# The falling product of a feed-forward layer as seven products of quadrants

### What does this kernel compute?

```python
# x (1, 2048, 1024) float32; D_FF = 2816
gate, up = jnp.split(h2 @ w_gate_up[l], 2, axis=-1)
f = (jax.nn.silu(gate) * up) @ w_down[l]        # (2048, 2816) @ (2816, 1024)
x = x + gt2 * rms_norm(f, g_post_ffn[l])
```

### Which lines change?

`w_down` and the activations of a chunk are seen as two by two quadrants: a quadrant of the activations is 256 tokens by 1408, one of `w_down` is 1408 by 512. Seven products (M1 to M7) of sums and differences of quadrants take the place of eight products of quadrants. A unit is one product at one k of eleven: six matmuls of 128x512. The 77 units run in three groups: M1, M2, M5, then M3, M6, then M4, M7. For each k GpSimd makes five sums of 128x512 (of `w_down`) and five of 128x256 (of activations); every unit has its operands split anew by ScalarE and VectorE, one 128x512 and one 128x256 each. A load brings the two or three quadrants of 128x512 that a group needs at one k, so quadrants are loaded 88 times per chunk, 256 KB each. At the ends of the groups ScalarE and VectorE combine the seven products into `down`, which then stands for `first_half` and `dbank` in the norm.

```diff
+KQ = KF // 2
+GROUPS = [("M1", "M2", "M5"), ("M3", "M6"), ("M4", "M7")]
+QUADS = [(11, 22), (12, 22, 11), (21, 11, 22)]
+B_TERMS = {"M1": (11, 22, 1), "M2": (11, None, 0), "M5": (22, None, 0), "M3": (12, 22, -1), "M6": (11, 12, 1),
+           "M4": (21, 11, -1), "M7": (21, 22, 1)}
+A_TERMS = {"M1": (11, 22, 1), "M2": (21, 22, 1), "M5": (11, 12, 1), "M3": (11, None, 0), "M6": (21, 11, -1),
+           "M4": (22, None, 0), "M7": (12, 22, -1)}
+UNITS = [(g, k, m) for g in range(3) for k in range(KQ) for m in GROUPS[g]]
+NU = len(UNITS)
+LOADS = 3 * KQ
+LOAD_SLOTS = 4
+ORDER = (2, 3, 0, 1)
+
+
+def load_of(u):
+    g, k, _ = UNITS[u]
+    return g * KQ + k
         x_lo, raw, row = ahead.x_lo, ahead.raw, ahead.row
-        a_hi = sb("a_hi", [P, KF, TOK], F32R)
-        a_lo = sb("a_lo", [P, KF, TOK], F32R)
+        a = sb("a", [P, KF, TOK])
+        a_hi = sb("a_hi", [P, 6, TOK // 2], F32R)
+        a_lo = sb("a_lo", [P, 6, TOK // 2], F32R)
+        b_hi = sb("b_hi", [P, 2, HALF], F32R)
+        b_lo = sb("b_lo", [P, 2, HALF], F32R)
+        quads = sb("quads", [P, LOAD_SLOTS, 3, HALF])
+        b_sum = sb("b_sum", [P, 3, HALF])
+        a_sum = sb("a_sum", [P, 3, TOK // 2])
...
-        first_half = sb("first_half", [P, TPC, HALF])
+        down = sb("down", [P, TPC, D])
...
+        banks = {"M1": dbank[0:2], "M2": dbank[2:4], "M5": (gbank[0], ubank[0]), "M3": (gbank[1], ubank[1]),
+                 "M6": dbank[2:4], "M4": (gbank[0], ubank[0]), "M7": dbank[0:2]}
...
+        def b_slot(u, whole, extra):
+
+            n = (u + 5) % 6
+            return whole[:, n // 2, n % 2 * HALF:(n % 2 + 1) * HALF] if n < 4 else extra[:, n - 4]
+
+        def b_source(u):
+            g, k, m = UNITS[u]
+            first, second, _ = B_TERMS[m]
+            if second is None:
+                return quads[:, load_of(u) % LOAD_SLOTS, QUADS[g].index(first)]
+            return b_sum[:, u % 3]
+
+        def a_quad(k, q):
+            return a[:, k + KQ * (q % 10 - 1), (q // 10 - 1) * (TOK // 2):q // 10 * (TOK // 2)]
+
+        def a_source(u):
+            g, k, m = UNITS[u]
+            first, second, _ = A_TERMS[m]
+            return a_quad(k, first) if second is None else a_sum[:, u % 3]
+
+        def quads_loaded(engine, c, u):
+            n = load_of(u)
+            slot = n % LOAD_SLOTS
+            engine.wait_ge(quads_in[slot], 16 * (c * loaded_total(slot) + loaded_count(n)))
...
-            def down_panel(c, n, s, m, half):
-                panel(c, UP + n, s, raw[:, s].rearrange("p (k n) -> p k n", n=HALF),
-                      wd[bass.ds(m, 1), :, :, half * HALF:(half + 1) * HALF].rearrange("a p k n -> p (a k) n"))
+            def load_quads(c, n):
+                if n >= LOAD_SLOTS:
+                    sp.wait_ge(unit_ready, 2 * (c * NU + last_unit(n - LOAD_SLOTS) + 1))
+                elif not isinstance(c, int) or c > 0:
+                    sp.wait_ge(unit_ready, 2 * c * NU)
+                g, k = divmod(n, KQ)
+                for i, q in enumerate(QUADS[g]):
+                    at = (k + KQ * (q // 10 - 1)) * P
+                    sp.dma_start(quads[:, n % LOAD_SLOTS, i], wd[at:at + P, (q % 10 - 1) * HALF:q % 10 * HALF]
+                                 ).then_inc(quads_in[n % LOAD_SLOTS], 16)
...
+                for n in range(LOAD_SLOTS):
+                    load_quads(c, n)
                 with sp.Fori(3, KF) as j:
                     up_pair(c, j)
-                with sp.Fori(0, DOWN // 2) as q:
-                    for s in range(2):
-                        down_panel(c, q * 2 + s, s, q * 2 + s, 0)
-                if not last:
-
-                    used(sp, c, UP - 1)
-                    load_x(c + 1)
-                down_panel(c, DOWN - 1, 0, DOWN - 1, 0)
-                down_panel(c, DOWN, 1, 0, 1)
-                with sp.Fori(0, DOWN // 2) as q:
-                    for s in range(2):
-                        down_panel(c, q * 2 + s + DOWN + 1, s, q * 2 + s + 1, 1)
-                if not last:
-                    up_pair(c + 1, 0)
+                for n in range(LOAD_SLOTS, LOADS):
+                    load_quads(c, n)
+                    if n == LOAD_SLOTS + 4 and not last:
+
+                        used(sp, c, UP - 1)
+                        load_x(c + 1)
+                    if n == LOAD_SLOTS + 8 and not last:
+                        up_pair(c + 1, 0)
                 for t in range(2):
...
+            def sums(c, u):
+                g, k, m = UNITS[u]
+                if u >= 3:
+                    pool.wait_ge(unit_ready, 2 * (c * NU + u - 2))
+                first, second, sign = B_TERMS[m]
+                if second is not None:
+                    quads_loaded(pool, c, u)
+                    at = [quads[:, load_of(u) % LOAD_SLOTS, QUADS[g].index(q)] for q in (first, second)]
+                    nc.gpsimd.tensor_tensor(b_sum[:, u % 3], at[0], at[1], ALU.add if sign > 0 else ALU.subtract
+                                            ).then_inc(b_summed, 1)
+                first, second, sign = A_TERMS[m]
+                if second is not None:
+                    if u < len(GROUPS[0]) * KQ:
+                        pool.wait_ge(act_made, c * KF + k + KQ + 3)
+                    nc.gpsimd.tensor_tensor(a_sum[:, u % 3], a_quad(k, first), a_quad(k, second),
+                                            ALU.add if sign > 0 else ALU.subtract).then_inc(a_summed, 1)
+
+            def chunk(c, first, last):
+                if not first:
+                    roots(c - 1)
+                for u in range(NU):
+                    sums(c, u)
+
+            chunks(pool, chunk)
...
-            def down_product(c, n, s, m, start, stop, refill=False):
-
-                pe.wait_ge(panel_ready, c * PANELS + UP + n + 1)
-                for i in range(2):
-                    wh, wl = p_hi[:, s, i * HALF:(i + 1) * HALF], p_lo[:, s, i * HALF:(i + 1) * HALF]
-                    for t in range(TPC):
-                        if refill and i == 0:
-
-                            pe.wait_ge(half_copied, c * TPC + t + 1)
-                        ah = a_hi[:, m * 2 + i, t * P:(t + 1) * P]
-                        al = a_lo[:, m * 2 + i, t * P:(t + 1) * P]
-                        begin, end = start and i == 0, stop and i == 1
-                        nc.tensor.matmul(dbank[t][:], ah, wh, start=begin, stop=False)
-                        nc.tensor.matmul(dbank[t][:], ah, wl, start=False, stop=False)
-                        mm = nc.tensor.matmul(dbank[t][:], al, wh, start=False, stop=end)
-                mm.then_inc(panel_used, 1)
...
+            def unit_product(c, u):
+                g, k, m = UNITS[u]
+
+                pe.wait_ge(unit_ready, 2 * (c * NU + u + 1))
+                if k == 0 and m == "M5":
+
+                    pe.wait_ge(act_made, c * KF + KF + 1)
+                if k == 0 and m == "M3":
+
+                    pe.wait_ge(act_made, c * KF + KF + 2)
+                if k == 0 and m == "M6":
+
+                    pe.wait_ge(vector_drained, c * 16 + 2)
+                    pe.wait_ge(scalar_drained, c * 4 + 2)
+                if k == 0 and m == "M4":
+
+                    pe.wait_ge(vector_drained, c * 16 + 4)
+                    pe.wait_ge(scalar_drained, c * 4 + 4)
+                bh, bl = b_slot(u, p_hi, b_hi), b_slot(u, p_lo, b_lo)
+                for t in range(2):
+                    ah, al = a_hi[:, u % 6, t * P:(t + 1) * P], a_lo[:, u % 6, t * P:(t + 1) * P]
+                    bank = banks[m][t]
+                    nc.tensor.matmul(bank[:], ah, bh, start=(k == 0), stop=False)
+                    nc.tensor.matmul(bank[:], ah, bl, start=False, stop=False)
+                    mm = nc.tensor.matmul(bank[:], al, bh, start=False, stop=(k == KQ - 1))
+                mm.then_inc(unit_used, 1)
...
-                for n in range(2 * DOWN):
-                    m = n % DOWN
-                    if n == DOWN - 1:
-
-                        pe.wait_ge(act_ready, (c + 1) * KF + 2)
-                    if last and n == 2 * DOWN - 1:
-                        last_product(c, n, n % 2, m)
-                    else:
-                        down_product(c, n, n % 2, m, m == 0, m == DOWN - 1, refill=(n == DOWN))
+                    pe.wait_ge(vector_drained, c * 16)
+                for u in range(NU):
+                    unit_product(c, u)
...
+            def unit_high_part(c, u):
+                g, k, m = UNITS[u]
+                if u >= 6:
+
+                    unit_done(act, c, u - 6)
+                elif 1 <= u <= 4:
+
+                    used(act, c, UP - 2 + (u - 1) // 2)
+                if B_TERMS[m][1] is None:
+                    quads_loaded(act, c, u)
+                else:
+                    act.wait_ge(b_summed, c * sums_before(B_TERMS, NU) + sums_before(B_TERMS, u + 1))
+                nc.scalar.activation(b_slot(u, p_hi, b_hi), b_source(u), ACT.Copy).then_inc(unit_high, 1)
+                if A_TERMS[m][1] is not None:
```

(244 more changed lines are left out.)

28 lines of the change are left out of this document (11 added, 17 removed).

### Where does the old version spend its time?

The page is one execution under the profiler, slowest core; times in us unless marked ns, Lnnn a source line. Parts: engine busy times, 40 slices in busy tenths (PEclk is TensorE's granted clock), DMA queues, the critical chain, the costliest instruction groups (busy, mean ns, idle before and its releaser), DMA issues. The chain is left out here.

```text
span 3232.2 us, 42237 instructions
## 1 busy us (share of the span) xinstructions
PE 2889.3 (89%) x14392; PEld 2338.4 (72%) x14392; DVE 1691.8 (52%) x3092; ACT 1571.3 (49%) x3006; POOL 323.3 (10%) x1001
## 2 busy tenths in 40 slices
PE   6578888788878888689897999999999999999998
PEld 2456666666666667578786888878888788888887
DVE  2246777677868878745454444244433544254433
ACT  0457777778787786875433222232223222232222
POOL 0112222212121120110111000000000000000000
PEclk8787889899989889789998999999999999999999
DMA  5000000000000000121356333343333433343333
GB/s 212 7 24 14 24 14 14 14 14 14 14 4 14 12 27 35 66 102 63 121 175 195 93 97 96 124 144 97 95 123 107 130 97 97 122 144 97 97 98 118
DMA packets 286883, 254.86 MB, mean 79 GB/s; under 512 B 8684, under 2 KB 238616, under 8 KB 286616
## 3 DMA queue, kind: packets, MB, share of 16 engines
q1 hardware_dynamic: 282584, 236.32, 23.6%
q10 hardware_dynamic: 4160, 16.78, 1.4%
HBM read 219.50 MB, written 33.57 MB: 78 GB/s over the span
## 5 line engine op out<-in xcount | busy, mean ns | idle before, releaser
L2104 ACT ACTIVATE p_hi<-raw 128x1024 fp32r<-128x1024 f32 x264 | 279.5, 1059 | 669.4 <-PE ubank L2038 339.0
L2183 DVE TENSOR_TENSOR p_lo<-raw,p_hi 128x1024 fp32r<-128x1024 f32 x264 | 323.5, 1225 | 404.8 <-ACT p_hi L2104 404.8
L1231 ACT ACTIVATE signs<-score,pick 128x512 int8<-128x512 f32 (+6 forms) x224 | 304.8, 1361 | 42.0 <-POOL pick L743 28.5
L1209 ACT ACTIVATE logit<-tbank 128x512 f32<-128x512 f32 (+3 forms) x448 | 215.1, 487 | 211.9 <-PE tbank L962 208.8
L1381 DVE TENSOR_SCALAR_CACHE_REDUCE above<-score,cand 128x384 uint8<-128x384 f32 (+6 forms) x224 | 315.8, 1410 | 3.7
L962 PE MATMUL tbank<-ident,logit 128*128 128x128 f32 x1336 | 249.3, 300 | 69.1 <-ACT logit L1199 61.4
L978 PE MATMUL obank<-vb,logit 128*128 128x64 f32 x2176 | 298.3, 282 | 0.0
L978 PEld LDWEIGHTS obank<-vb,logit 128*128 128x128 f32 x2176 | 292.0, 207 | 0.0
L2036 PE MATMUL gbank<-x_hi,p_hi 128*128 128x512 f32 x704 | 276.5, 393 | 14.8 <-DVE p_lo L2183 14.8
L847 PE MATMUL work<-w_in,h_T 128*128 128x512 f32 (+1 forms) x768 | 283.2, 516 | 0.7 <-ACT h_T L1040 0.7
L2037 PE MATMUL gbank<-keys,p_hi 128*128 128x512 f32 x704 | 275.9, 392 | 0.0
(11 more groups left out here) (236 smaller groups left out, 5143.3 us busy)
## 6 DMA issues: line engine op xcount, KB each, us to landing
raw<-in_w_gate_up SPq DMA_DIRECT2D x176, 512.0 KB, 3.8
raw<-in_w_down SPq DMA_DIRECT2D x88, 512.0 KB, 3.7
w_in<-in_w_ada ACTq DMA_DIRECT2D x4, 4096.0 KB, 13.1
wada<-in_w_ada SPq DMA_DIRECT2D x4, 2048.0 KB, 15.5
row<-in_x SPq DMA_DIRECT2D x16, 512.0 KB, 3.9
mixT<-oT SPq DMA_DIRECT2D x32, 256.0 KB, 2.3
x_rows<-in_x SPq DMA_DIRECT2D x16, 512.0 KB, 4.7
x<-x_rows SPq DMA_DIRECT2D x16, 512.0 KB, 3.1
```

What stands on the lines that cost most here:

```text
L1231: nc.scalar.activation(signs[:, 0:L], score[:, b % 2, 0:L], ACT.Sign, scale=-1.0, bias=pick[:].bitcast(F32), accum_out=less_more[:]).then_ ...
L2104: nc.scalar.activation(p_hi[:, s], raw[:, s], ACT.Copy).then_inc(panel_high, 1)
L2183: nc.vector.tensor_tensor(p_lo[:, s], raw[:, s], p_hi[:, s].bitcast(F32), ALU.subtract).then_inc(panel_ready, 1)
```

### What were the times without the change?

| | |
|---|---|
| measured time, median of 3 | 3232.58 us |
| profiled execution, its own time | 3233.96 us |
| span of the profile | 3232.2 us |
| mean granted TensorE clock | 0.929 |
| TensorE busy | 2889.3 us (89%) |
| VectorE busy | 1691.8 us (52%) |
| ScalarE busy | 1571.3 us (49%) |
| GpSimd busy | 323.3 us (10%) |
| HBM read, written | 219.50 MB, 33.57 MB |

### What did the forecast say?

The prediction took TensorE as the falling half's bound before, and GpSimd as pacing the second and third groups after. Per chunk -15 + 15 + 5, plus 4 at the end, made +24 us: 3257 us, range 3212 to 3300.

### Did it help?

Slower: a run takes 5.9% more time than it did.

The changed kernel took 3422.72 us in the median (3421.29 to 3423.95, four runs) beside 3233.38 us for the kernel before: a ratio of 1.0586, interval 1.0568 to 1.0605, 189 us slower. The prediction had 3257 us and a range from 3212 to 3300.

The account below looks back on a forecast made before the run.

Parts of the forecast that it names:

- What TensorE gives back: Falling half: 66 of 528 matmuls a chunk go, 15.0 us, 60 us in four chunks, if other engines keep up.
- ScalarE and VectorE both fit, near 1.05 us a unit: Falling half: each engine's two operations per unit take near 1.05 us, under TensorE's 1.37, with little room.
- GpSimd sets the pace at 3.2 to 3.6 us a step: Second and third groups: GpSimd's two long and one short sums per k outlast TensorE's 2.74 us for two units.
- The term of 10 to 19 us lost per chunk: Second and third groups: 22 steps at GpSimd's pace lose 10 to 19 us a chunk, eating the 15 gained.
- The seams and the loads: Combinations, squares, next split: about 4 us a chunk, about 4 more at the end; doubled w_down loads should fit.
- The way to the other side: GpSimd's halves really cost half, 3.0 us a step, and seams hide: about 28 us gained, 3205 us; faster 0.22.
- Slower: Whole kernel: slower by over 0.2%, chance 0.70, forecast at +24 us.

### Why was the prediction wrong?

The kernel took 3422.7 us where 3257 were forecast, 189 us slower than before instead of 24.

**The main cause.** While GpSimd adds two tensors from SBUF, VectorE's subtraction of two tensors in SBUF stands still for most of its time, and the other way round. In the second group of products a step (two units, one k) holds four subtractions and three additions. The two engines took turns over them and needed 4.59 us, where TensorE needs 2.74. With additions of the same shapes that no engine waited for, the kernel took 3372.5 us; without any additions it took 3192.3. With the additions whole and VectorE's subtractions cut to eight columns it took 3233.2 us, and with GpSimd writing constants in place of the sums, reading almost nothing, it took 3215.6 with every subtraction at its undisturbed length. GpSimd's additions thus cost 41 us when VectorE has almost nothing to subtract, and 230 us when it subtracts whole operands.

The Trainium skill has this rule in "SBUF — State Buffer", section "SBUF: two separate sides": a pair of ports is shared by VectorE and GpSimd, "an **exclusive lock**, not a bandwidth split", and an operation of VectorE with two inputs in SBUF contends for it against a GpSimd operation that reads SBUF. The traces agree in the main: a 128x256 subtraction issued in the middle of an addition ended 0.28 us after that addition did, and 1.51 us after it was issued; and with constants in place of sums it took 0.42 us. The turns are not complete, though: the step of 4.59 us is about 0.5 us shorter than the two engines' undisturbed work laid end to end (the working is in the last section).

**What TensorE gives back: right.** The forecast was 66 matmuls fewer in a chunk at 0.228 us, 60 us in four chunks. The matmuls are gone (14392 before, 14128 after). Without the additions the four falling halves, 120.9 us each before, took 107.4 to 107.8, 53 us less in all, and the kernel gained 40.

**"ScalarE and VectorE both fit, near 1.05 us a unit": the step that failed, for VectorE.** The forecast priced a unit's two subtractions from rows of the kernel before (0.69 us, and about 0.37 estimated for the half width), in which GpSimd was busy for only 11 of the 1452 us of the feed-forward. ScalarE kept to its sum (0.63 and 0.42 us, with GpSimd busy). VectorE's subtractions without additions took 0.69 and 0.42 us, 1.11 us a unit; beside the additions their mean was 0.91 and 1.24 us (279.8 and 383.4 us over 308 units), 2.15 us a unit, and VectorE was busy 51.00 of 51 us.

**"GpSimd sets the pace at 3.2 to 3.6 us a step": right for an engine by itself, wrong here.** The forecast had 1.25 to 1.4 us and 0.7 to 0.8 us an addition; beside a VectorE with little to do they took 1.33 and 0.79 us, and a step 3.22. Beside a busy one they took 1.68 and 1.01. The term of 10 to 19 us lost per chunk became 58 (165.5 us against 107.5 without additions); with VectorE cut to eight columns it was 11 (118.2 us). The first group, three units for each k, was to lose nothing (3.4 to 3.8 us under TensorE's 4.1); there a step took 5.54 us (the pattern of VectorE's timeline at 2018.78 us comes again at 2024.32). The two prices were worked out engine by engine, and the faster was taken to hide behind the slower; they had to be nearly added.

The warning lay in the trace before the change: the same addition of 128x1024 took 2.38 us once and 2.67 in the mean of sixteen, and the forecast took the gap as a band of 12% and did not ask for its cause. Those sixteen run from 2.34 to 3.17 us. In that trace an addition from 194.15 us on took 2.47 us, and a 128x384 multiply-and-add of VectorE with two tensors in SBUF, issued beside it at 194.43, took 2.60 us, where the eleven others of its shape took 0.62 in the mean.

**The seams and the loads: right in size.** The seams are the combinations of the seven products, the squares behind them and the next chunk's split. With all of them, the doubled loads and no additions the kernel took 3192.3 us, 20 above what the 60 us of matmuls taken out would leave. The forecast's sum had 5 us a chunk and 4 at the end, 24; its reasons gave about 4 a chunk, which with the 4 at the end makes 20. The loads ran at 274 GB/s for a DMA share of 0.82 with TensorE busy for 38.4 of 40 us.

**The way to the other side** was that additions at half the price of 128x1024 (3.0 us a step) would leave 28 us gained, 3205 us, which lay below the stated range. Even GpSimd nearly undisturbed needed 3.22 us a step, and the time was then that of before, 3233.2 against 3232.5.

**The direction was right, but not for its reason.** "Slower" had a chance of 0.70, on GpSimd's own pace. That pace alone brought the kernel back to the time before and no further; what made it slower, the two engines' waiting for each other, stood in no term and in no rival.

### What carries over to other kernels?

An idle GpSimd is no free adder for a chain in which VectorE works on two SBUF tensors: add the durations of the two engines and compare the sum, not each one, with TensorE's step. Here that was 2 x 1.11 + 3.27 = 5.5 us at most (two units' subtractions, and two long additions and a short one), 4.59 measured, against 2.74. When an operation's mean lies well above its shortest in a trace, look at what ran on the other engine at that moment before using either number. Here a subtraction of half the width took twice as long (1.50 against 0.68 us) because it waited after it was issued; the profile books such a wait as busy time, so VectorE showed 51.00 of 51 us busy and no idle time.

### What did the runs show that was not expected?

- Taking turns does not cost the full sum. A two-product step took 4.59 us, while the shortest durations of its operations add to 5.45 (2 x 0.68 + 2 x 0.41 + 2 x 1.27 + 0.73). Part of that is overlap on the same engine: undisturbed, VectorE starts a unit's two subtractions every 0.94 us where it is not kept waiting, and GpSimd needs 3.22 us for its three additions, 5.1 us together. The other 0.5 us fit a fixed part of each operation that passes beside the other engine's work: a subtraction on eight columns took 0.15 us at its shortest, and a 128x256 subtraction of 0.41 us ended 0.28 us after the addition. No run isolates that part.
- The order in which the two engines meet repeats, so the same subtraction is hit each time: in the second group, from 2078 us to 2125, the 128x512 ones alternate between 0.68 and 1.22 us, and the 128x256 ones are all at 1.5. That is how the smaller one came out dearer.
- An addition of 128x512 on GpSimd with one tile as both operands took 1.04 us at its shortest, with two different ones 1.27.
- TensorE's busy time rose (2889.3 to 2918.5 us) although 264 matmuls were gone. It was fed in bursts: the high-by-high matmuls of the units took 0.40 to 0.53 us in the mean, by bank, against 0.39 before, and the granted clock was 0.95 to 0.97 in the windows from 2051 us on, where it had been 1.00.
